# Two scratch halves for the turned rows, a later second read of x^T, later last sigmoids

### Which function is being tuned?

```python
h = rms_norm(x, norm1_g)
z = h @ w_in
rq, rk, rv, rg, mq, mk, mv, gr, gm = jnp.split(z, SPLIT_IDX, axis=-1)
ret = from_heads(group_rms(retention(rq, rk, rv))) * jax.nn.silu(rg)
y_ret = ret @ w_ret_o
y_moba = from_heads(moba_attention(mq, mk, mv)) @ w_moba_o
bg_r, bg_m = jnp.split(b_gate, 2)
merged = sigmoid(gr + bg_r) * y_ret + sigmoid(gm + bg_m) * y_moba
x = x + merged @ w_out
h2 = rms_norm(x, norm2_g)
x = x + square(relu(h2 @ w_up)) @ w_down
return rms_norm(x, normf_g)
```

### What was edited?

The scratch tensor gets two halves, used in turn, so the write of a turn waits for the read of the turn two before it; this holds for the turns ahead of the gates and for those of the MLP. In SyncE's order the second read of x^T and the read of the final gain move behind the last turn's read and the second output-weight load. In ScalarE's order the sigmoids of turn 7 move from behind the high part of unit 32 to behind the copy of the first MoBA output's side half.

```diff
@@ -113,7 +113,7 @@
     out_v = out[0].rearrange("(t p) d -> p t d", p=P)
     xt_v = start.rearrange("q p c -> p q c")[:, :, 0:2 * T]
     turned_v = turned.rearrange("(t p) d -> p t d", p=P)
-    hid_to = hid_turned.rearrange("(b i) (g a j) -> a i g b j", b=4, a=4, j=32)
+    hid_to = hid_turned.rearrange("h (b i) (g a j) -> h a i g b j", b=4, a=4, j=32)
     turned_to = turned.rearrange("(t j) (k a i) -> a j k t i", j=32, a=4, i=32)
 
     with ExitStack() as ctx:
@@ -338,17 +338,17 @@
             def blocks_to_memory(m):
 
                 sp.wait_ge(rows_blocked, 2 * m + 2)
-                if m:
-                    sp.wait_ge(rows_back, 16 * m)
+                if m > 1:
+                    sp.wait_ge(rows_back, 16 * m - 16)
                 for a in range(4):
                     blocks = row_blocks[32 * a:32 * a + 32, :].rearrange("p (g b j) -> p g b j", b=4, j=32)
-                    sp.dma_start(hid_to[a], blocks).then_inc(rows_out, 16)
+                    sp.dma_start(hid_to[m % 2, a], blocks).then_inc(rows_out, 16)
 
             def turned_back(m):
 
                 into = qk[:, 4 * m:4 * m + 4, :] if m < O_NAT else gates[:, 4 * (m - O_NAT):4 * (m - O_NAT) + 4, :]
                 sp.wait_ge(rows_out, 64 * m + 64)
-                sp.dma_start(into.rearrange("p f t -> p (f t)"), hid_turned).then_inc(rows_back, 16)
+                sp.dma_start(into.rearrange("p f t -> p (f t)"), hid_turned[m % 2]).then_inc(rows_back, 16)
 
             for u in range(SLOTS + 1, U_OUT):
                 if u in (11, 14, 16, 18, 30):
@@ -357,37 +357,37 @@
                     blocks_to_memory({9: 0, 11: 1, 14: 2, 16: 3, 28: 4, 30: 5}[u])
                 load(*unit(u))
 
-            sp.wait_ge(rv_made, RET_HEADS)
-            sp.dma_start(x2_t.rearrange("p (q c) t -> p q (c t)", q=4), xt_v).then_inc(x_again, 16)
-
             turned_back(5)
             blocks_to_memory(6)
-            sp.wait_ge(moba_made, HEAD_PAIRS)
-            sp.dma_start(gf, normf_g.rearrange("(a d) -> a d", a=1).to_broadcast([P, D])).then_inc(gf_loaded, 16)
             load(*unit(U_OUT))
             turned_back(6)
             blocks_to_memory(7)
             load(*unit(U_OUT + 1))
+            turned_back(7)
+            sp.wait_ge(rv_made, RET_HEADS)
+            sp.dma_start(x2_t.rearrange("p (q c) t -> p q (c t)", q=4), xt_v).then_inc(x_again, 16)
+
+            sp.wait_ge(moba_made, HEAD_PAIRS)
+            sp.dma_start(gf, normf_g.rearrange("(a d) -> a d", a=1).to_broadcast([P, D])).then_inc(gf_loaded, 16)
             load(*unit(U_OUT + 2))
-            turned_back(7)
             for u in range(U_OUT + 3, U_DOWN + 3):
                 load(*unit(u))
 
             def hidden_to_memory(c):
 
                 sp.wait_ge(hid_blocked, 2 * c + 2)
-                if c > 0:
-                    sp.wait_ge(hid_back, 16 * c)
+                if c > 1:
+                    sp.wait_ge(hid_back, 16 * c - 16)
                 for a in range(4):
                     blocks = hid_blocks[32 * a:32 * a + 32, :].rearrange("p (g b j) -> p g b j", b=4, j=32)
-                    sp.dma_start(hid_to[a], blocks).then_inc(hid_out, 16)
+                    sp.dma_start(hid_to[c % 2, a], blocks).then_inc(hid_out, 16)
 
             def hidden_back(c):
 
                 sp.wait_ge(hid_out, 64 * c + 64)
                 if c > 0:
                     sp.wait_ge(hid_lo, 2 * c)
-                sp.dma_start(staged[:, 2 * PIECE:3 * PIECE], hid_turned).then_inc(hid_back, 16)
+                sp.dma_start(staged[:, 2 * PIECE:3 * PIECE], hid_turned[c % 2]).then_inc(hid_back, 16)
 
             hidden_to_memory(0)
             load(*unit(U_DOWN + 3))
@@ -604,8 +604,6 @@
                     sigmoids(O_NAT + 1)
                 elif u == U_RET + 1:
                     sigmoids(O_NAT + 2)
-                elif u == U_RET + 3:
-                    sigmoids(O_NAT + 3)
 
             def merged_out(m):
                 act.wait_ge(merged_made, m + 1)
@@ -615,6 +613,7 @@
             make_side(O_RET + 3)
             make_hi(*unit(U_MOBA + AHEAD))
             make_side(O_MOBA)
+            sigmoids(O_NAT + 3)
             make_side(O_MOBA + 1)
             for m in range(4):
                 merged_out(m)
@@ -1419,7 +1418,7 @@
         arrays[f"{name}_dram"] = a
         args.append(nc.dram_tensor(f"{name}_dram", a.shape, mybir.dt.from_np(a.dtype), kind="ExternalInput").ap())
     args.append(nc.dram_tensor("turned_dram", (T, D), F32, kind="Internal").ap())
-    args.append(nc.dram_tensor("hid_turned_dram", (P, 2 * 512), F32, kind="Internal").ap())
+    args.append(nc.dram_tensor("hid_turned_dram", (2, P, 2 * 512), F32, kind="Internal").ap())
     args.append(nc.dram_tensor("out_dram", (1, T, D), F32, kind="ExternalOutput").ap())
     hybrid_block(nc, *args)
     r = run_bass_kernel_spmd(nc, [arrays], core_ids=[0])
```

### Where does the old version spend its time?

One profiled execution on the slowest core, in us unless ns is written; L12 is line 12 of the kernel. 1 busy time (PEld: TensorE's weight loads), 2 busy tenths in 40 slices (PEclk: granted clock), 3 DMA queues, 4 the chain that ended last, 5 costly groups with the idle time before them and its releaser, 6 DMA issues.

```text
span 406.8 us, 4825 instructions
## 1 busy us (share of the span) xinstructions
PE 397.6 (98%) x1898; PEld 330.4 (81%) x1898; DVE 262.8 (65%) x290; ACT 211.2 (52%) x266; POOL 4.9 (1%) x12
## 2 busy tenths in 40 slices
PE   8999999999999999999899999999999999999994
PEld 7888888887877877888788888888888888888883
DVE  4766545765875775385959797675556575646534
ACT  5785364354546565694337643544444344545513
POOL 0000000000000000000000000000000000000001
PEclk9999999999999999999999999999999999999998
DMA  8999869699344676789415479899999887873102
GB/s 319 417 419 288 230 265 285 176 425 354 105 131 180 155 207 222 224 227 387 184 41 191 182 279 253 247 283 389 159 383 319 296 236 255 204 285 80 52 2 103
DMA packets 89876, 95.98 MB, mean 236 GB/s; under 512 B 76544, under 2 KB 76800, under 8 KB 81408
## 3 DMA queue, kind: packets, MB, share of 16 engines
q1 hardware_dynamic: 89712, 95.69, 71.4%
q10 hardware_dynamic: 144, 0.02, 0.0%
HBM read 85.21 MB, written 10.49 MB: 235 GB/s over the span
## 4 chain that ended last, share of the span: by engine, by line
PE 85%; DMA 8%; issue 2%; SPq 1%; ACT 1%; DVE 1%; POOLq 0%; POOL 0%; DVEq 0%; ACTq 0%
PE pair L1139 29%; PE pair L1369 21%; PE heads L1314 11%; DMA staged<-hid_turned_dram 5%; PE retv L1314 5%; PE work L1314 5%; PE pair L1103 4%; PE pair L1164 2%; PE pair L1106 2%; DMA w_raw<-weights_dram 2%; DMA hid_turned_dram<-staged 1%; PE pair L1168 1%; SPq L345 1%; PE heads L1189 1%; PE heads L1197 1%
## 5 line engine op out<-in xcount | busy, mean ns | idle before, releaser
L727 DVE TENSOR_TENSOR w_lo<-w_raw,w_hi 128x2048 fp32r<-128x2048 f32 x65 | 147.8, 2282 | 63.8 <-ACT w_hi L452 63.8
L452 ACT CAST w_hi<-w_raw 128x2048 fp32r<-128x2048 f32 x65 | 124.0, 1910 | 88.5 <-DMA w_raw<-weights_dram 29.3
L1139 PE MATMUL pair<-w_hi,act_a 128*128 128x512 f32 x368 | 117.5, 394 | 0.0
L1139 PEld LDWEIGHTS pair<-w_hi,act_a 128*128 128x128 f32 x368 | 69.1, 188 | 15.4 <-issue 1.2
L1369 PE MATMUL pair<-w_hi,act_b 128*128 128x512 f32 x256 | 79.8, 389 | 0.0
L1139 PE MATMUL pair<-w_lo,act_a 128*128 128x512 f32 x184 | 71.7, 390 | 0.0
L1369 PEld LDWEIGHTS pair<-w_hi,act_b 128*128 128x128 f32 x256 | 48.1, 188 | 9.9
L1369 PE MATMUL pair<-w_lo,act_b 128*128 128x512 f32 x128 | 49.8, 389 | 0.0
L1314 PE MATMUL heads<-w_hi,act_c 128*128 128x512 f32 x128 | 41.9, 389 | 0.0
L1139 PEld LDWEIGHTS pair<-w_lo,act_a 128*128 128x128 f32 x184 | 34.6, 188 | 7.0
L1369 PEld LDWEIGHTS pair<-w_lo,act_b 128*128 128x128 f32 x128 | 24.0, 188 | 5.0
(11 more groups left out here) (125 smaller groups left out, 427.5 us busy)
## 6 DMA issues: line engine op xcount, KB each, us to landing
w_raw<-weights_dram SPq DMA_DIRECT2D x66, 1024.0 KB, 6.1
hid_turned_dram<-staged SPq DMA_DIRECT2D x64, 128.0 KB, 3.1
staged<-hid_turned_dram SPq DMA_DIRECT2D x12, 512.0 KB, 6.0
staged<-start_dram SPq DMA_DIRECT2D x4, 512.0 KB, 5.6
qk<-hid_turned_dram SPq DMA_DIRECT2D x4, 512.0 KB, 7.2
w_raw<-weights_dram SPq DMA_DIRECT2D x2, 512.0 KB, 7.4
nat_b<-x_dram SPq DMA_DIRECT2D x1, 1024.0 KB, 14.6
nat_b<-start_dram SPq DMA_DIRECT2D x1, 1024.0 KB, 7.2
```

The costliest lines, as they stand in the source:

```text
L452: nc.scalar.copy(w_hi[:, slot, :], w_raw[:, slot, :]).then_inc(hi_made, 1)
L727: nc.vector.tensor_tensor(w_lo[:, slot, :], w_raw[:, slot, :], w_hi[:, slot, :].bitcast(F32), ALU.subtract).then_inc(lo_made, 1)
L1139: ins = nc.tensor.matmul(pair[parity][:, t, :], moving[:, 4 * half + k, part, t * P:(t + 1) * P], w[:, k, :], start=(half == 0 and k == 0 ...
```

### How long did it take before?

| what | value |
|---|---|
| median of 3 runs | 408.98 us |
| the profiled execution | 408.55 us, span 406.8 us |
| TensorE (PE) busy | 397.6 us, 98% of the span |
| VectorE (DVE), ScalarE (ACT) busy | 262.8 us, 211.2 us |
| PE busy from 160 to 180, 180 to 200, 200 to 390 us | 20.00 of 20, 18.29 of 20, 190 of 190 us |
| granted TensorE clock, 0 to 390 us | 1.00 in each stretch |
| reading back a turn, issue to landing, median | 6.0 us (512 KB) |
| second read of x^T, issue to landing | 7.2 us (1024 KB) |

### Faster or slower?

The kernel now needs 0.56% less time.

The kernel after the change takes 406.70 us (median of 5 runs, 406.39 to 406.81) against 408.55 us of the kernel before beside it (5 runs, 408.30 to 408.99). The ratio is 0.9944 with a 95% interval of 0.9931 to 0.9958: faster by 0.4 to 0.7%. The two medians alone give 0.9955, inside that interval. The profiled execution took 406.70 us with a span of 404.9 us; before it was 408.55 us with 406.8 us.

The account below looks back on a forecast made before the run. The prediction took TensorE, busy 98% of the span, to bound the kernel. Removing its two waits, 0.6 + 1.1 = 1.7 us, was to give 407.3 us, with a range of 406.6 to 408.2 us.

Parts of the forecast that it names:

- The main cause: ScalarE before the third MoBA output: idle 3.59 us until turn 7 lands, then 1.71 us of sigmoids, delaying the side copy.
- the size of the gain: At the second and third MoBA outputs: both TensorE waits go, or nearly, 0.6 + 1.1 = 1.7 us.
- one removal: On ScalarE: without the 1.71 us of sigmoids and the wait for turn 7, the side copy runs at about 190.5.
- VectorE's read of the first MoBA output: After the low part, which runs until about 195.3: VectorE reads the first MoBA output until about 196.0 us.
- TensorE was to ask for the third output: At the third MoBA output: without its 0.6 us wait, TensorE asks for it at about 196.4 us.
- The two halves were to buy nothing in the MLP: In the MLP: no gain from the two scratch halves, as TensorE doesn't wait for the turns there.
- The way to a slower kernel: Turn 7 lands after 194 us; sigmoids hold TensorE some 2 us more, 411.0 us; chance of slower by over 0.2%: 0.03.

### Why was the prediction right in its direction and short in its size?

**The main cause was named rightly.** The change wins because ScalarE is no longer held, just when the last retention output is ready, by sigmoids whose gate rows come back late from memory. Before, ScalarE was idle for 3.59 us until those rows landed, then spent 1.71 us on the sigmoids, and the side copy of the output started 2.22 us after TensorE had gone on to the next one. After, it starts 0.20 us after that: 2.02 us sooner. TensorE reaches its third MoBA output 1.99 us sooner. The two numbers agree because the chain from the side copy by way of VectorE's read sets that start in both kernels: TensorE begins 0.15 us after the read has ended, before and after. From there to the end nothing is given back: from the first MoBA output to the end of the span it took 216.42 us before and 214.39 us after.

The Trainium skill, page "PSUM — Partial Sum Buffer", section "Engine vs sequencer instructions", says that ScalarE's queue is strictly first in, first out. The trace agrees: in the kernel before, TensorE had ended the last retention output at 189.42 + 1.11 = 190.53 us by the profile, and its copy, which stands behind the sigmoids, ran only at 192.60 us.

**The step that failed is the size of the gain.** The prediction added up TensorE's two waits from the view of waits, 0.6 us ahead of the second MoBA output and 1.1 us ahead of the third, and took the sum of 1.7 us for all that could be won. The starts of TensorE's groups give 1.99 us. Before, the first stalled group started 193.94 - 192.71 = 1.23 us after the group ahead of it, unstalled it starts 193.32 - 192.84 = 0.48 us after: 0.75 us, not 0.60. For the second it is (198.11 - 196.37) - (196.25 - 195.65) = 1.14 us, not 1.10, and about 0.1 us of this wait is still there after the change, by estimate from the 0.60 us that are left between these starts against 0.48. The span from 193.94 to 196.37 us was also 0.10 us longer than the same work after. The waits were too small because a wait is counted from the end that the profile gives the matmul ahead, and that end lies behind the point where the next matmul could have started: an unstalled group of 0.64 us is followed after 0.48 us. The Trainium skill, page "Perfetto Trace Analysis", section "Tensor Engine Instruction (MATMUL, LD_WEIGHTS)", says that the profiler estimates the end of a TensorE instruction; these overlapping records are in line with that.

The other part of the miss is the base. The forecast of 407.3 us was taken off a median of 408.98 us, near the top of three runs that reached down to 408.3 us; in the five runs beside the change the median was 408.55 us. The measured 406.70 us came out near the low end of the range, 406.6 us; the measured ratio of 0.9944 applied to 408.55 us, 406.3 us, is just under it.

**What it did not see: the three parts each do the same job.** It described the moved sigmoids and the earlier gate rows as one removal. With the sigmoids moved and nothing else, the kernel took 406.42 us although the rows were read back as late as before (184.38 against 184.01 us). With the two scratch halves alone it took 406.94 us, and with the later x^T read alone 406.98 us, both with the sigmoids in their old place. The whole change took 406.70 us, and 408.55 and 409.03 us are the kernel before beside these runs. ScalarE has about 3.2 us of idle time ahead of the side copy in the kernel after. Either the 1.71 us of sigmoids fit into it because the rows are back in time, or they are moved out of it. The gain is not a sum of three gains, and the parts can't be priced by subtraction. The later x^T read appeared in the prediction only as a risk; alone it moved the issue of the last gate rows' read from 184.01 to 181.38 us, and both of TensorE's waits were gone.

**What held.** VectorE's read of the first MoBA output was to end at about 196.0 us; it ended at 195.42 + 0.68 = 196.10 us. TensorE was to ask for the third output at about 196.4 us and started it at 196.25 us, in an execution that came to this stage 0.13 us later; that is 0.3 us sooner than forecast, the mis-sized gain again. The two halves were to buy nothing in the MLP: with one scratch tensor in the MLP and the sigmoids moved, TensorE was busy for 190.00 of the 190 us from 200 to 390 us, as with two. The way to a slower kernel, the later x^T read crowding the gate rows until they land after 194 us, did not come: the sigmoids at 194.00 us did not wait, and the last three reads of gate rows took 4.9 to 5.9 us from issue to landing, against 6.4 to 7.9 us before. The very last, issued at 176.59 us, was back by 182.5 us.

**Less waiting for weights was not the cause.** ScalarE's waits for weight transfers fell from 29.3 to 12.0 us in all, which could look like the reason. With the sigmoids moved alone they stayed at 28.7 us, with the later x^T read alone they were 23.7 us and with the halves alone 10.8 us, at the same gain each time.

### What carries over to other kernels?

When an engine waits in program order for something slow, ask what stands ready behind it in its queue: moving the waiting instruction behind the ready ones can win as much as making the slow thing fast, and here it took three lines. Where one wait can be removed in several ways, try each alone before crediting all of them. Price a TensorE stall by the starts of the groups around it, compared with the same groups where they run unstalled; the wait rows gave 1.7 of 1.99 us.

### What did the runs show of the hardware that was not expected?

With the two scratch halves put in alone, SyncE took 5.70 us (171.96 to 177.66 us) to issue the four block writes of the last gate turn, one of them 3.54 us; in the kernel before no issue of the last two gate turns' writes took over 0.70 us. One write of an early turn, at 30 us, took 3.21 us to issue there too. In the 4 us ahead of the slow issues the final gain's read (168.00 us), a weight read (168.73 us) and the read of the turn before (170.62 us) had been issued; the x^T read of 158.94 us had landed 7.2 us after its issue. The four writes took up to 6.1 us to land, against 3.1 us before. What the issue waited for was not isolated.

By these times the slow issue did not hold the last gate rows back. Their read stands in SyncE's order behind a weight load that waited for VectorE to release a slot, at 178.74 + 2.29 = 181.03 us. The load went out at 181.06 us and the read right behind it at 181.44 us; the last of the four writes had landed at about 181.3 us (176.99 us and 4.3 us to landing). The read took 7.2 us, and so the sigmoids still waited 0.92 us.
